# Attention scores in a ring of five half banks, with one bank of outputs

### What is the reference?

```python
def attend(q_blk):
    s = jnp.einsum('bhqd,bhkd->bhqk', q_blk, k) * scale      # q and k are 96 wide, normalized and rotated
    p = jax.nn.softmax(s, axis=-1)
    return jnp.einsum('bhqk,bhkv->bhqv', p, v)               # v is 64 wide
```

### What does the change do?

The scores get five banks, 0 to 4, as a ring of half steps: half `i` of step `n` lies in bank `(2n + i) % 5`. The second half of step `n + 2` and the first half of step `n + 3` are now issued together, so that a first half waits for the exponential of three steps earlier. Where a step's halves lie in banks 4 and 0, which aren't adjacent (every fifth step), its exponential is two instructions of 512 columns. The outputs have bank 5 alone, so a block's first output step waits for VectorE's reading of the block before; that step is issued one step later, and one unit of side work is moved ahead in its place.

```diff
--- before.py
+++ after.py
@@ -856,7 +856,7 @@
     idle3 = [FIRST3 + 1, FIRST3 + 1]
     spare_, now_, left_, d_, e_, last_ = 0.0, None, 0, 0, 0, 0
     for n_ in range(FIRST3, 1024):
-        spare_ = min(spare_, 1.0) + RATE3
+        spare_ = min(spare_, 1.0) + RATE3 + (1.0 if n_ % 32 == 0 else -1.0 if n_ % 32 == 1 else 0.0)
         if d_ < len(due3) and due3[d_][0] <= n_:
             free_ = [b_ for b_ in range(2) if idle3[b_] <= n_ and not (now_ is not None and bank_of3[now_] == b_)]
             if free_:
@@ -882,15 +882,20 @@
     HAT3 = {last_ + 2 + b_ * 18 + 2 * k_: (b_, k_) for b_ in range(4) for k_ in range(8)}
     assert max(HAT3) < 1022, last_
 
-    order3 = [("k", 0, 0), ("s", 0), ("s", 1), ("v", 0, 0), ("k", 0, 1), ("v", 0, 1), ("k", 0, 2)]
+    order3 = [("k", 0, 0), ("s", 0, 0), ("s", 0, 1), ("s", 1, 0), ("s", 1, 1), ("v", 0, 0), ("k", 0, 1), ("s", 2, 0), ("v", 0, 1), ("k", 0, 2)]
     for n_ in range(1024):
         if n_ + 2 < 1024:
-            order3.append(("s", n_ + 2))
+            order3.append(("s", n_ + 2, 1))
+        if n_ + 3 < 1024:
+            order3.append(("s", n_ + 3, 0))
         if n_ < 26 and n_ % 2 == 0:
             order3.append(("k", 0, 3 + n_ // 2))
         if n_ < 28 and n_ % 2 == 1:
             order3.append(("v", 0, 2 + n_ // 2))
-        order3.append(("p", n_))
+        if n_ % 32 == 1 and n_ > 32:
+            order3.append(("p", n_ - 1))
+        if n_ % 32 or n_ == 0:
+            order3.append(("p", n_))
         order3 += after3[n_]
         if n_ in HAT3:
             order3.append(("h", *HAT3[n_]))
@@ -900,8 +905,10 @@
     work3 = [[e for e in order3 if (e[0] in ("k", "v", "t") or (e[0] in PARTS3 and e[2] == 0)) and bank_of3[e if e[0] not in PARTS3 else e[:2]] == b_]
              for b_ in range(2)]
     before3 = {e: w_[r_ - 1] for w_ in work3 for r_, e in enumerate(w_) if r_}
-    def outputs3(u):
-        return bank(4 + u % 2)
+    PO3 = bank(5)
+
+    def half3(n, i):
+        return bank((2 * n + i) % 5)
 
     def place3(*e):
 
@@ -1008,27 +1015,25 @@
                 if d == 7:
                     m.then_inc(*C.inc("T_ps", (g, p)))
             elif e[0] == "s":
-                n = e[1]
-                h, qb, kp = n // 128, n // 32 % 4, n % 32
-                if n >= 2:
-                    pe.wait_ge("exp", n - 2)
-                pe.wait_ge("kh", h * 16 + kp // 2)
-                for i in range(2):
-                    kt = kp * 2 + i
-                    m = pe.e.matmul(bank(n % 2 * 2 + i), lhsT=Kh2[h % 2][:, kt * 128:(kt + 1) * 128], rhs=QT(h)[0:96, qb * TB:(qb + 1) * TB],
-                                    start=True, stop=True)
-                m.then_inc(*C.inc("scores", n))
+                _, n, i = e
+                h, qb, kt = n // 128, n // 32 % 4, n % 32 * 2 + i
+                if n >= 3 - i:
+                    pe.wait_ge("exp", n - 3 + i)
+                pe.wait_ge("kh", h * 16 + kt // 4)
+                m = pe.e.matmul(half3(n, i), lhsT=Kh2[h % 2][:, kt * 128:(kt + 1) * 128], rhs=QT(h)[0:96, qb * TB:(qb + 1) * TB], start=True, stop=True)
+                if i == 1:
+                    m.then_inc(*C.inc("scores", n))
             elif e[0] == "p":
                 n = e[1]
                 h, u, kp = n // 128, n // 32, n % 32
                 pe.wait_ge("vh", (h // 2) * 16 + kp // 2)
                 pe.wait_ge("exp", n)
-                if kp == 0 and u >= 2:
-                    pe.wait_ge("o", u - 2)
+                if kp == 0 and u >= 1:
+                    pe.wait_ge("o", u - 1)
                 for i in range(2):
                     kt = kp * 2 + i
                     for j in range(4):
-                        m = pe.e.matmul(outputs3(u)[:, j * 128:j * 128 + 65], lhsT=pt4[n % 4][:, i * 512 + j * 128:i * 512 + (j + 1) * 128],
+                        m = pe.e.matmul(PO3[:, j * 128:j * 128 + 65], lhsT=pt4[n % 4][:, i * 512 + j * 128:i * 512 + (j + 1) * 128],
                                         rhs=Vp[:, kt, h % 2, 0:65], start=(kt == 0 and j == 0), stop=(kt == 63), skip_group_check=True)
                 m.then_inc(*C.inc("pv", n))
 
@@ -1039,7 +1044,12 @@
             act.wait_ge("scores", n)
             if n >= 4:
                 act.wait_ge("pv", n - 4)
-            a.activation(out=pt4[n % 4][:], in_=ps4[n % 2], func=AF.Exp).then_inc(*C.inc("exp", n))
+            at = 2 * n % 5 * 512
+            if at == 2048:
+                a.activation(out=pt4[n % 4][:, 0:512], in_=half3(n, 0), func=AF.Exp)
+                a.activation(out=pt4[n % 4][:, 512:1024], in_=half3(n, 1), func=AF.Exp).then_inc(*C.inc("exp", n))
+            else:
+                a.activation(out=pt4[n % 4][:], in_=psum[:, at:at + 1024], func=AF.Exp).then_inc(*C.inc("exp", n))
 
     def heads_back(dve, e):
         _, p, qb = e
@@ -1101,7 +1111,7 @@
             elif e[0] == "p" and e[1] % 32 == 31:
                 n = e[1]
                 h, u, qb = n // 128, n // 32, n // 32 % 4
-                po = outputs3(u).rearrange("p (j c) -> p j c", j=4)
+                po = PO3.rearrange("p (j c) -> p j c", j=4)
                 dve.wait_ge("pv", n)
                 if u >= 2:
                     dve.wait_ge("o", u - 2)
```

### Where does the old version spend its time?

One profiled execution on the slowest core, in us unless ns is written; L12 is line 12 of the kernel. 1 busy time (PEld: TensorE's weight loads), 2 busy tenths in 40 slices (PEclk: granted clock), 3 DMA queues, 4 the chain that ended last, 5 costly groups with the idle time before them and its releaser, 6 DMA issues.

```text
span 2273.9 us, 48392 instructions; the slowest of 8 cores (2261.8 to 2273.9 us)
## 1 busy us (share of the span) xinstructions
PE 2101.2 (92%) x18202; PEld 1139.1 (50%) x18202; DVE 922.2 (41%) x1385; ACT 1365.6 (60%) x1657; POOL 689.3 (30%) x833
## 2 busy tenths in 40 slices
PE   4885899999999999999998988879998799999999
PEld 4662455565556555555554444444443344444444
DVE  6895641424244222433034456643333522313224
ACT  3775799999999999999996345541122211010110
POOL 3784266101652015531001556760000010110110
PEclk9996899999999999999999999989999899999999
DMA  8783553434454354546227010123115232551536
GB/s 139 107 130 50 116 94 34 94 39 87 60 84 71 57 82 60 90 46 119 30 86 153 14 19 1 17 48 65 33 17 88 79 37 25 51 50 13 55 31 169
DMA packets 230850, 150.18 MB, mean 66 GB/s; under 512 B 174160, under 2 KB 205408, under 8 KB 229856
## 3 DMA queue, kind: packets, MB, share of 16 engines
q0 software_dynamic: 202064, 81.28, 31.8%
q1 hardware_dynamic: 28560, 65.80, 9.4%
HBM read 219.14 MB, written 8.66 MB: 100 GB/s over the span
## 4 chain that ended last, share of the span: by engine, by line
PE 64%; ACT 13%; DVE 7%; POOL 5%; issue 5%; DMA 4%; ACTq 0%; DVEq 0%; SPq 0%; POOLq 0%
PE psum L82 33%; PE psum L1018 15%; ACT pt L1042 11%; PE psum L1031 7%; PE psum L991 3%; PE psum L999 2%; POOL gS L1290 2%; DMA xs<-xT 1%; PE psum L976 1%; DMA rkb<-rkd 1%; POOL rr L1336 1%; DMA xgb<-xT 1%; POOL OBt L1341 1%; POOL Qr L1297 1%; DVE y L1599 1%
## 5 line engine op out<-in xcount | busy, mean ns | idle before, releaser
L1042 ACT ACTIVATE pt<-psum 128x1024 bf16<-128x1024 f32 x1024 | 983.6, 1022 | 35.8 <-PE psum L1018 27.2
L1031 PEld LDWEIGHTS psum<-Vp,pt 128*128 128x128 bf16 x8192 | 384.8, 97 | 242.4 <-issue 3.5
L1031 PE MATMUL psum<-Vp,pt 128*128 128x65 bf16 x8192 | 416.4, 193 | 0.7 <-ACT pt L1042 0.7
L1018 PE MATMUL psum<-QTodd,Kh 96*128 96x512 bf16 x1024 | 303.5, 377 | 10.4 <-ACT pt L1042 6.6
L1018 PE MATMUL psum<-OA,Kh 96*128 96x512 bf16 x1024 | 308.2, 382 | 2.4 <-DVE Kh L1062 1.3
L1858 ACT ACTIVATE f<-psum 128x512 f32<-128x512 f32 x88 | 52.5, 597 | 351.4 <-PE psum L82 351.4
L82 PE MATMUL psum<-x1n,wgu 128*128 128x512 bf16 x960 | 210.8, 382 | 0.0
L1062 DVE SCALAR_TENSOR_TENSOR Kh<-psum,gg,rkb 64x512 bf16<-64x512 f32 x128 | 95.1, 743 | 171.3 <-PE psum L976 170.8
L1871 DVE TENSOR_TENSOR actT<-psum,f 128x512 bf16<-128x512 f32 x88 | 60.9, 692 | 239.1 <-PE psum L82 239.1
L82 PE MATMUL psum<-actT,wdn 128*128 128x512 bf16 x704 | 152.4, 379 | 0.0
L82 PEld LDWEIGHTS psum<-x1n,wgu 128*128 128x128 bf16 x960 | 94.4, 98 | 115.0 <-issue 3.3
(11 more groups left out here) (250 smaller groups left out, 2926.6 us busy)
## 6 DMA issues: line engine op xcount, KB each, us to landing
rkb<-rkd SPq DMA_DIRECT2D x64, 512.0 KB, 4.0
xgb<-xT POOLq DMA_DIRECT2D x32, 512.0 KB, 10.0
xs<-xT SPq DMA_DIRECT2D x64, 256.0 KB, 2.8
xk<-xT POOLq DMA_DIRECT2D x48, 256.0 KB, 4.8
xw<-xR POOLq DMA_DIRECT2D x48, 256.0 KB, 5.2
yT<-f SPq DMA_DIRECT2D x32, 256.0 KB, 3.1
wgu<-wgu POOLq DMA_DIRECT2D x30, 256.0 KB, 5.7
wvp<-wvall POOLq DMA_DIRECT2D x10, 512.0 KB, 9.0
```

The costliest lines, as they stand in the source:

```text
L1018: m = pe.e.matmul(bank(n % 2 * 2 + i), lhsT=Kh2[h % 2][:, kt * 128:(kt + 1) * 128], rhs=QT(h)[0:96, qb * TB:(qb + 1) * TB], start=True, st ...
L1031: m = pe.e.matmul(outputs3(u)[:, j * 128:j * 128 + 65], lhsT=pt4[n % 4][:, i * 512 + j * 128:i * 512 + (j + 1) * 128], rhs=Vp[:, kt, h % 2 ...
L1042: a.activation(out=pt4[n % 4][:], in_=ps4[n % 2], func=AF.Exp).then_inc(*C.inc("exp", n))
```

### How fast was the old version?

| What | us |
|---|---|
| median of 3 runs (lowest, highest) | 2356.43 (2277.78, 2418.87) |
| profiled execution, its own time | 2275.43 |
| its span on the slowest core (all cores 2261.8 to 2273.9) | 2273.9 |
| TensorE matmul busy | 2101.2 (92%) |
| ScalarE busy | 1365.6 (60%) |
| VectorE busy | 922.2 (41%) |
| GpSimd busy | 689.3 (30%) |

### What was expected?

The prediction took the two-place score ring as the bound, with both engines close behind. From the profiled 2275 us, 38 us off for the pace and some 6 us back for the single output bank gave about 2245 us, range 2215 to 2315.

### Did it help?

The edit saved 1.4% of the run time.

The changed kernel took 2245.21 us (median of 4 runs, 2239.92 to 2248.9). Against the kernel before on the same chip the ratio is 0.9863, with a 95% interval of 0.9846 to 0.988: 1.4% faster, about 31 us.

The account below looks back on a forecast made before the run.

Parts of the forecast that it names:

- The loop as the bound: Attention before: the two-place score ring closes a loop of 1.91 us for two exponentials, 0.955 us each, setting the pace.
- A wide exponential can start every 0.91 us, a split one costs some 0.06 more: ScalarE: 0.85 us for 1024 columns plus about 0.06 per instruction, paid twice in a fifth of the steps: 0.92 us.
- From 0.957 to 0.92 us a step: Attention pace: 1024 steps, each shortened from 0.957 to 0.92 us, take 38 us off.
- 1.08 side matmuls a step: TensorE in the attention: side work of about 0.22 x 1.08 beside 0.43 for scores and 0.24 for outputs, 0.91 us per step.
- The opened loop at 1.70 us for two steps: Score ring after: only one half of 0.38 us stands behind the freeing exponential, so the loop gives about 1.70 us for two.
- 6 us lost to the single bank of outputs: Outputs' bank, read 32 times before the next block begins: some 6 us come back, the postponed step hiding most of it.
- work outside the attention is unchanged: Rest of the kernel outside the attention: no change in its work, so no term in the sum.
- The way to a slower kernel: ScalarE's own pace is 0.96 us, fixed part 0.107; 205 splits add 22 us: 2297 us; slower by over 2%: 0.05.

Follow-up runs that it names:

- the kernel with the old wait: Changed kernel, but both halves of a step's scores issued together and both waiting for the exponential of two steps earlier; ratio 1.0007 to the kernel before.

### Why the prediction came out as it did

The main cause is what the prediction named: before, a ring of two places for scores closed a loop from exponential to scores to exponential, of 1.91 us for two steps, and the ring of five half banks opened it. Shown by two kernels that differ in one wait: with first halves of scores that wait for the exponential of two steps earlier, the kernel with five half banks took 1.0007 of the time before; with first halves that wait only for the last reader of their own bank, 0.9846. The change itself gave 0.9863, about 31 us.

The mechanism was right. What failed is a term of the sum: 6 us were to come back for the single bank of outputs, and as a change of its own the single bank cost 0.9 us, with an interval from -1.8 to 3.6. The time was met all the same, since on the slowest core a stop of TensorE that the sum didn't hold took 7 us. That is luck. The base was a second fault: 2245 us was reckoned from the profiled 2275 us, but the forecast didn't say that the median of the kernel before, 2356 us, isn't its base.

Point by point:

- **The loop as the bound, not ScalarE, though ScalarE's exponentials showed only 35.8 us of idle.** Right. In the trace of the kernel with the old wait the loop is again 1.91 us, with the same 0.15 us hand-overs on both sides of the scores.
- **A wide exponential can start every 0.91 us, a split one costs some 0.06 more.** Right, though the trace of the kernel before doesn't show 0.91: the closest starts there lie 0.92 apart (701.16 to 702.08). The chain of waits of the changed kernel: start, length to the next piece, what.

```profile
1062.78 0.77 ACT pt L1052
1063.68 0.79 ACT pt L1052
1064.59 0.80 ACT pt L1052
1065.49 0.73 ACT pt L1049
1066.45 0.82 ACT pt L1052
1067.38 1.01 ACT pt L1052
1068.49 0.79 ACT pt L1052
```

  Wide ones start 0.903 us apart (1062.78 to 1065.49, three of them), the split one at 1065.49 is followed after 0.96. Four wide and one split make 0.915 a step. Of 0.903, (1022 - 597) x 2 = 850 ns are the columns and 53 ns belong to the instruction. The Trainium skill, Perfetto Trace Analysis, section Optimizing Scalar/DVE Operations, puts ScalarE's overhead for an instruction on PSUM at about 51 ns, and the trace agrees with its 53. It also says that the profiled latency is about twice the overhead, as the write's acknowledgement overlaps the next instruction; here the length holds 1022 - 850 = 172 ns beside the columns, over three times the 53, and the measurement decides.
- **From 0.957 to 0.92 us a step, and so 38 us for the pace.** Right in the difference: counted between 300 and 1000 us, the pace went from 0.970 to 0.933, which is 37.5 us over 1024 steps. Both ends were put 0.013 too low, and that cancels. Before, 983.6 / 1024 was taken for the pace, but that is ScalarE's busy time for a step and leaves its waits out. After, TensorE's 1.08 side matmuls a step were taken as an average that lies below ScalarE's pace. But they come as one in most steps and two in about every twelfth. The timeline of the changed kernel around the interval of 1.11 us above (1067.38 to 1068.49), ScalarE's second half of the split exponential and TensorE:

```profile
1065.98 0.73 ACT L1050 ACTIVATE pt<-psum 128x512 bf16<-128x512 f32 x1
...
1066.85 0.59 PE L1023 MATMUL psum<-OA,Kh 96*128 96x512 bf16 x2
...
1067.28 0.41 PE L1036 MATMUL psum<-Vp,pt 128*128 128x65 bf16 x8
...
1067.52 0.59 PE L1006 MATMUL psum<-kro,xw 128*128 128x512 bf16 x2
...
1067.96 0.60 PE L1023 MATMUL psum<-OA,Kh 96*128 96x512 bf16 x2
...
1068.85 0.60 PE L1023 MATMUL psum<-OA,Kh 96*128 96x512 bf16 x2
```

  From one pair of scores to the next it takes 1.11 us here (1066.85 to 1067.96), with two matmuls of side work, and the ring doesn't cover it, since the plain steps, 0.89 apart when TensorE has to catch up (the next pair starts at 1068.85), win little on ScalarE's 0.915: the first score matmul of the later pair ends at 1067.96 + 0.38 = 1068.34, and the exponential starts 0.15 later, at 1068.49. Over the 749 steps from 300 to 1000 us the distances of starts exceed ScalarE's own (medians 0.904 and, behind a split, 0.955) by 14.2 us in all; 9.0 us of that stand at the 63 steps of this kind, with two matmuls of side work before the scores and the exponential right behind them. In the kernel before, 70 such steps in the same stretch cost 7.7 us over the loop's 0.955.
- **The opened loop at 1.70 us for two steps.** That is without a split. At a split it is 1.89: the exponential that starts at 1065.49 ends at 1066.71 (1065.98 + 0.73), the scores run from 1066.85 to 1067.23, the next exponential starts at 1067.38. ScalarE's own two steps would take 0.96 + 0.903, so the loop still ends last there, by some 0.02 us.
- **6 us lost to the single bank of outputs.** Wrong; this is the step that failed. With one bank of outputs and the postponed step as the only changes to the kernel before, the ratio was 1.0004 (0.9992 to 1.0016). With the postponement taken out of the changed kernel, TensorE waited 11.3 us for VectorE. So the postponement hides all that these runs can see, not most.
- **Nothing else in the sum, as work outside the attention is unchanged.** Outside it that holds to 1.4 us. Inside it the slowest core had a loss for which the sum had no term. TensorE and ScalarE of the changed kernel near 1000 us:

```profile
998.57 0.25 PE L1036 MATMUL psum<-Vp,pt 128*128 128x65 bf16 x3
...
1003.08 0.44 PE L1036 MATMUL psum<-Vp,pt 128*128 128x65 bf16 x5 [4.26 <-issue]
...
1004.53 1.02 ACT L1052 ACTIVATE pt<-psum 128x1024 bf16<-128x1024 f32 x1 [4.64 <-PE psum L1023]
...
1009.69 0.60 ACT L1049 ACTIVATE pt<-psum 128x512 bf16<-128x512 f32 x1 [0.70 <-PE psum L1023]
```

  TensorE stands still for 4.26 us in the middle of an output step, waiting for nothing that the profile shows. After it the granted clock is 0.67 on average between 1003 and 1012 us (1.00 from 980 to 998), and three steps take 1.72 us each. From the exponential at 998.76 to the one at 1009.69 four steps take 10.9 us instead of 3.7: 7.2 us lost. Of the other cores one has this stop, the second slowest. The kernel before has it at the same step on one core, for 1.2 us. Why TensorE stops there stays open.
- **The total.** 38 - 6 was forecast. On the slowest core 37.5 and nothing for the bank came, less 7.2 for the stop: 30.3, and the attention shrank by 30.9. So 2245 us was met because an unforeseen loss stood where the 6 us had been. The forecast was reckoned from the profiled 2275 us, as 1.3% less, and the comparison gave 1.4%. But set against the median of 2356 us of the kernel before, 2245 us reads as a gain of 4.7%, which the change never had. The text should have said that the median wasn't its base.
- **The way to a slower kernel, 0.96 us as ScalarE's own pace.** Refuted: wide exponentials start 0.903 us apart, and splitting every fifth one in the kernel before, with nothing else changed, cost 8 us and not 22.

What bounds the attention now is ScalarE at 0.915 us a step, with TensorE and the loop through the split step so close behind that uneven steps show. That is read from the trace; no run here took work from either engine to test it.

### What carries over to other kernels?

A loop through two engines can set the pace while both look busy: take one buffer, follow its reader, the writer that waits for that reader and the next reader, and see whether the distance comes out the same each time with hand-overs of one fixed length. If it does, free the buffer in smaller pieces or add half a place; a cheap source may be a buffer whose wait can be hidden by postponing one step. When the loop is open, reckon the engines by their uneven steps and not by the average. Take a pace from the distance of starts over a long stretch, and compare the slowest core with the median of the cores: here the steps gave 37.5 us and the slowest core kept 31.

### What did the runs show of the hardware?

Two engines in a loop pay a hand-over each time: from the end of an exponential to the start of the scores that waited for it 0.14 to 0.15 us, and from the end of the scores to their exponential 0.15 us. The "idle" columns don't hold it: before, ScalarE was drawn 99% busy, since the other place's exponential covered the gap. The length of a ScalarE instruction in the trace depends on its neighbours: the same 1024 columns were drawn 1023 ns long (median, from 1019 to 1027) when each waited for its scores, and 1103 ns (up to 1171) when they were issued ahead, though their starts then lay closer. The mean length is thus no measure of an engine's pace; the distance of starts is.
